# A wkv recurrence over two halves of 128 tokens, with one renewal of the state

**Trace summary.** The page is one execution under the profiler, slowest core; times in us unless marked ns, Lnnn a source line. Parts: engine busy times, 40 slices in busy tenths (PEclk is TensorE's granted clock), DMA queues, the critical chain, the costliest instruction groups (busy, mean ns, idle before and its releaser), DMA issues.

```text
span 1561.6 us, 21530 instructions
## 1 busy us (share of the span) xinstructions
PE 1491.0 (95%) x8432; PEld 952.6 (61%) x8433; DVE 463.7 (30%) x835; ACT 233.8 (15%) x469; POOL 22.0 (1%) x69
## 2 busy tenths in 40 slices
PE   6999999999989999999899999999999999999998
PEld 3766775544445444444585657777768564777775
DVE  1355544411111111111453422111144472211112
ACT  1231002300000000000313430000031052100001
POOL 2000000000000000000000000000000000000000
PEclk9999999999999999999999999999999999999999
DMA  9665523899999999999999050444276933144420
GB/s 370 219 258 217 220 110 141 341 404 423 422 417 393 426 426 426 427 427 424 407 402 351 19 222 30 162 162 161 81 264 246 397 116 108 55 162 162 161 81 27
DMA packets 89962, 400.82 MB, mean 257 GB/s; under 512 B 7040, under 2 KB 12288, under 8 KB 63264
## 3 DMA queue, kind: packets, MB, share of 16 engines
q1 hardware_dynamic: 89888, 399.73, 64.6%
HBM read 398.66 MB, written 1.05 MB: 256 GB/s over the span
## 4 chain that ended last, share of the span: by engine, by line
PE 76%; DMA 9%; DVE 7%; issue 3%; DVEq 3%; ACT 1%; SPq 0%; ACTq 0%
PE psum L1358 20%; PE psum L1027 13%; PE psum L1371 10%; DMA ring<-in_moe_up 6%; PE psum L1173 4%; PE psum L637 4%; PE psum L1321 4%; PE psum L1015 2%; DMA arena<-in_w_mod 2%; PE psum L760 2%; PE psum L1206 2%; DMA ring<-in_ada_w 1%; PE psum L566 1%; PE psum L1191 1%; DVE arena L1903 1%
## 5 line engine op out<-in xcount | busy, mean ns | idle before, releaser
L1027 PE MATMUL psum<-ring,arena 128*64 128x256 f32 (+1 forms) x2240 | 306.0, 426 | 18.8 <-DMA ring<-in_moe_up 8.2
L1358 PE MATMUL psum<-arena,ring 128*128 128x256 f32 x1408 | 311.3, 379 | 0.3
L1358 PEld LDWEIGHTS psum<-arena,ring 128*128 128x128 f32 x1408 | 267.1, 190 | 54.3 <-issue 19.8
L1027 PEld LDWEIGHTS psum<-ring,arena 128*64 128x64 f32 x2240 | 162.8, 137 | 170.5 <-issue 77.1
L1371 PE MATMUL psum<-ring,arena 128*128 128x512 f32 x352 | 157.9, 592 | 0.0
L2052 DVE TENSOR_SCALAR arena<-psum,cols 128x256 f32<-128x256 f32 x44 | 23.9, 544 | 323.3 <-PE psum L1358 323.3
L1173 PE MATMUL psum<-arena,ring 128*128 128x256 f32 x512 | 112.2, 380 | 1.5 <-DVE arena L1461 1.5
L1371 PEld LDWEIGHTS psum<-ring,arena 128*128 128x128 f32 x352 | 66.9, 190 | 66.3 <-issue 63.6
L1173 PEld LDWEIGHTS psum<-arena,ring 128*128 128x128 f32 x512 | 96.8, 190 | 16.6 <-issue 3.6
L1816 DVE TENSOR_TENSOR arena<-psum,arena 128x256 f32<-128x256 f32 x32 | 13.6, 425 | 252.1 <-PE psum L1027 252.1
L2392 ACT ACTIVATE arena<-arena 128x256 f32<-128x256 f32 x44 | 18.3, 416 | 415.8 <-DVE arena L2058 415.8
(11 more groups left out here) (383 smaller groups left out, 1238.7 us busy)
## 6 DMA issues: line engine op xcount, KB each, us to landing
ring<-in_moe_gate SPq DMA_DIRECT2D x28, 2048.0 KB, 19.4
ring<-in_moe_up SPq DMA_DIRECT2D x28, 2048.0 KB, 17.8
ring<-in_moe_down SPq DMA_DIRECT2D x28, 2048.0 KB, 18.1
arena<-in_w_mod SPq DMA_DIRECT2D x32, 1024.0 KB, 10.0
ring<-in_ada_w SPq DMA_DIRECT2D x12, 2048.0 KB, 10.4
ring<-in_w_qkv SPq DMA_DIRECT2D x12, 2048.0 KB, 15.0
ring<-in_w_ffn_gate SPq DMA_DIRECT2D x10, 2048.0 KB, 8.0
ring<-in_w_ffn_up SPq DMA_DIRECT2D x10, 2048.0 KB, 12.6
```

Of the source, the lines that this page charges most:

```text
L1027: ins = mm(bank[b][o, 0:n], lhsT, w[:, half * n:(half + 1) * n], start=first, stop=last, tile_position=(0, 64 * half))
L1358: last = mm(b[:, k * TOK:(k + 1) * TOK], sl[k][2][:, c, j * P:(j + 1) * P], hTd[:, c, :], start=(c == 0), stop=(c == DC - 1))
```

**Timings so far.**

| what | before |
|---|---|
| time, median of 3 runs | 1554.64 us (1552.86 to 1556.13) |
| the profiled execution: its time, its span | 1563.66 us, 1561.6 us |
| TensorE matmul busy in the span | 1491.0 us (95%) x8432 |
| VectorE busy in the span | 463.7 us (30%) x835 |
| DMA queue 1: share of 16 engines | 64.6% |
| chain that ended last, by engine | PE 76%; DMA 9%; DVE 7% |

**Computes.**

```python
def step(state, inp):
    r_t, w_t, k_t, v_t, a_t, b_t = inp
    sa = jnp.einsum('bhvk,bhk->bhv', state, a_t)
    state = (state * w_t[:, :, None, :] + sa[..., None] * b_t[:, :, None, :]
             + v_t[..., None] * k_t[:, :, None, :])
    return state, jnp.einsum('bhvk,bhk->bhv', state, r_t)
_, y = lax.scan(step, s0, seq)          # 256 steps, s0 = 0
```

**Change tried.** The four decay sums of 64 tokens are still scanned one by one, but the first chunk of each half is shifted by its own end value, so that decays are centred at the middle of a half of 128 tokens. The masks keep whole triangles of 128 by 128. The second chunk of a half gets the first chunk's share by a product of `gram` with the first chunk's U (`p_first_half`) in place of a state. The state is made once, from the first half, and is read once by the second. The order of the steps between the levels and behind the inverse changes with it. The loops of `y_v` and `y_u` change places.

```diff
@@ -154,6 +154,7 @@
         powh = small[:, 38:40]
         fcol = small[:, 40:48]
         dend = small[:, 48:64].rearrange("p (m c) -> p m c", m=NM)
+        dstate = small[:, 72:76]
         silc = small[:, 64:72]
         spare = small[:, 72:80]
         half_sq = small[:, 88:92]
@@ -473,8 +474,8 @@
                 nc.gpsimd.affine_select(out=t_, in_=ones[:, :], compare_op=cmp, fill=0.0, base=0,
                                         pattern=[[1, P]], channel_multiplier=-1).then_inc(S("upper_made"), 1)
             pool.wait_ge(S("upper_made"), 3)
-            nc.gpsimd.tensor_tensor(mask_ar[:, 0, :], bones[:, :], upper[:, :], ALU.mult).then_inc(S("masks_made"), 1)
-            nc.gpsimd.tensor_tensor(mask_ar[:, 1, :], bones[:, :], upper_inc[:, :], ALU.mult).then_inc(S("masks_made"), 1)
+            nc.gpsimd.tensor_copy(mask_ar[:, 0, :], upper[:, :]).then_inc(S("masks_made"), 1)
+            nc.gpsimd.tensor_copy(mask_ar[:, 1, :], upper_inc[:, :]).then_inc(S("masks_made"), 1)
             g(nc.gpsimd.memset(keep[:, :], 1.0))
             nc.gpsimd.memset(keep[:, :].rearrange("p (c t) -> p c t", t=CH)[:, :, 0:1], 0.0)\
                 .then_inc(S("masks_made"), 1)
@@ -802,13 +803,21 @@
                               tokv[:, T, h * HD:(h + 1) * HD], start=(h == 0), stop=False, skip_group_check=True)
                 last.then_inc(S("pv_done"), 1)
 
-            def p_state(c):
-
-                ps = slice(64 * (c % 2), 64 * (c % 2) + 64)
-                pe.wait_ge(S("state_ready"), c)
+            def p_state():
+
+                pe.wait_ge(S("state_ready"), 1)
                 for m in range(NM):
-                    last = mm(bank[7][ps, m * P:(m + 1) * P], arT[:, 0, m, c * CH:(c + 1) * CH],
-                              Mst[:, m, :], start=False, stop=False, skip_group_check=True)
+                    last = mm(bank[7][:, m * P:(m + 1) * P], arT[:, 0, m, P:TOK], Mst[:, m, :], start=False, stop=False,
+                              skip_group_check=True)
+                last.then_inc(S("p_state"), 1)
+
+            def p_first_half(T):
+
+                pe.wait_ge(S("u_ready"), 2 * T + 1)
+                for h in range(8):
+                    last = mm(bank[7][64:128, h * HD:(h + 1) * HD], gram[0:64, T * 8 + h, 64:128],
+                              U[0:64, T, h * HD:(h + 1) * HD], start=False, stop=False, skip_group_check=True,
+                              tile_position=(0, 64))
                 last.then_inc(S("p_state"), 1)
 
             def u_of(c):
@@ -821,37 +830,35 @@
                               start=True, stop=True, tile_position=(ps.start, ps.start))
                 last.then_inc(S("u_done"), 1)
 
-            def d_state(c):
-
-                T, ps = c // 2, slice(64 * (c % 2), 64 * (c % 2) + 64)
-                pe.wait_ge(S("u_ready"), c + 1)
+            def d_state():
+
+                pe.wait_ge(S("u_ready"), 2)
                 for m in range(NM):
                     fs = slice(m * P, (m + 1) * P)
-                    mm(bank[2][:, fs], tokb[ps, T, fs], U[ps, T, fs], start=True, stop=False)
-                    last = mm(bank[2][:, fs], tokk[ps, T, fs], tokv[ps, T, fs], start=False, stop=True)
+                    mm(bank[2][:, fs], tokk[:, 0, fs], tokv[:, 0, fs], start=True, stop=False)
+                    last = mm(bank[2][:, fs], tokb[:, 0, fs], U[:, 0, fs], start=False, stop=True)
                 last.then_inc(S("ds_done"), 1)
 
             def y_v(T):
 
                 b = bank[5 + T]
-                for hh in range(2):
-                    for m in range(NM):
+                for m in range(NM):
+                    for hh in range(2):
                         h = 2 * m + hh
                         mm(b[64 * hh:64 * hh + 64, m * P:(m + 1) * P], tokv[:, T, h * HD:(h + 1) * HD],
                            gram[:, T * 8 + h, 384:512], start=(m == 0), stop=False, skip_group_check=True)
 
-            def y_state(c):
-                T = c // 2
+            def y_state():
+
                 for m in range(NM):
-                    o = m * P + (c % 2) * CH
-                    last = mm(bank[5 + T][:, o:o + CH], Mst[:, m, :], arT[:, 1, m, c * CH:(c + 1) * CH],
-                              start=False, stop=False, skip_group_check=True)
+                    last = mm(bank[6][:, m * P:(m + 1) * P], Mst[:, m, :], arT[:, 1, m, P:TOK], start=False, stop=False,
+                              skip_group_check=True)
                 last.then_inc(S("y_state"), 1)
 
             def y_u(T):
                 pe.wait_ge(S("u_ready"), 2 * T + 2)
-                for hh in range(2):
-                    for m in range(NM):
+                for m in range(NM):
+                    for hh in range(2):
                         h = 2 * m + hh
                         last = mm(bank[5 + T][64 * hh:64 * hh + 64, m * P:(m + 1) * P], U[:, T, h * HD:(h + 1) * HD],
                                   gram[:, T * 8 + h, 128:256], start=False, stop=True, skip_group_check=True)
@@ -861,22 +868,21 @@
             v_terms(0)
             y_v(0)
 
-            inverse(1, ((lambda: u_of(0),), (lambda: d_state(0),),
-                        (lambda: p_state(1), lambda: y_state(1)), (lambda: u_of(1),),
-                        (lambda: d_state(1), lambda: y_u(0))))
-            pe.wait_ge(S("xt_ready"), 24)
-            pe.wait_ge(S("pb_ready"), 2)
-            v_terms(1)
+            def second_terms():
+
+                pe.wait_ge(S("pb_ready"), 2)
+                v_terms(1)
+                p_state()
+
+            inverse(1, ((lambda: u_of(0),), (lambda: p_first_half(0),), (lambda: u_of(1),),
+                        (d_state, lambda: y_u(0)), (second_terms,)))
+            u_of(2)
             y_v(1)
-            p_state(2)
-            y_state(2)
-            u_of(2)
+            p_first_half(1)
+            y_state()
             fill(1)
-            d_state(2)
+            u_of(3)
             fill(1)
-            p_state(3)
-            y_state(3)
-            u_of(3)
             pe.wait_ge(S("routed"), 1)
             pe.wait_ge(S("levels_made"), 3)
             for c in range(DC):
@@ -1520,6 +1526,10 @@
             for m in range(NM):
                 d(V.tensor_tensor_scan(out=cum[:, m, :], data0=keep[:, :], data1=sw[:, m, :], initial=0.0,
                                        op0=ALU.mult, op1=ALU.add))
+            d(V.tensor_copy(dend, cum.rearrange("p m (c t) -> p m c t", t=CH)[:, :, :, CH - 1:CH].squeeze(3)))
+            first = cum.rearrange("p m (s c t) -> p m s c t", s=NT, t=CH)[:, :, :, 0, :]
+            d(V.tensor_tensor(first, first, dend[:, :, 0:2 * NT:2].unsqueeze(3).broadcast_to([P, NM, NT, CH]), ALU.subtract))
+            d(V.tensor_tensor(dstate, dend[:, :, 1], dend[:, :, 2], ALU.add))
             d.to(V.tensor_tensor(sw, cum, sw, ALU.subtract), "cum_done")
 
             dve.wait_ge(S("a_ready"), 4)
@@ -1540,7 +1550,6 @@
             dve.wait_ge(S("kk_norm"), 1)
             d(V.tensor_tensor(kkn, kkn, tmp1, ALU.mult))
             dve.wait_ge(S("exps_done"), 3)
-            d(V.tensor_copy(dend, eL.rearrange("p m (c t) -> p m c t", t=CH)[:, :, :, CH - 1:CH].squeeze(3)))
             d(V.tensor_tensor(tmp1, kkn, aT, ALU.mult))
             dve.wait_ge(S("lora_done"), 6)
             d(V.scalar_tensor_tensor(out=arT[:, 0], in0=kkn, scalar=-1.0, in1=sw, op0=ALU.mult, op1=ALU.mult))
@@ -1605,15 +1614,11 @@
                 dve.wait_ge(S("u_done"), c + 1)
                 d.to(V.tensor_copy(U[ps, c // 2, :], bank[2][ps, :]), "u_ready")
 
-            def state_of(c):
+            def state_of():
                 for m in range(NM):
-                    d(V.tensor_scalar(DCm[:, m, :], bones[:, :], dend[:, m, c:c + 1], None, ALU.mult))
-                dve.wait_ge(S("ds_done"), c + 1)
-                ds = bank[2].rearrange("p (m v) -> p m v", m=NM)
-                if c > 0:
-                    d(V.tensor_tensor(Mst, Mst, ds, ALU.add))
-                    ds = Mst
-                d.to(V.tensor_tensor(Mst, ds, DCm, ALU.mult), "state_ready")
+                    d(V.tensor_scalar(DCm[:, m, :], bones[:, :], dstate[:, m:m + 1], None, ALU.mult))
+                dve.wait_ge(S("ds_done"), 1)
+                d.to(V.tensor_tensor(Mst, bank[2].rearrange("p (m v) -> p m v", m=NM), DCm, ALU.mult), "state_ready")
 
             def y_of(T):
                 dve.wait_ge(S("y_done"), T + 1)
@@ -1652,11 +1657,9 @@
 
             inverse(0)
             pb_of(0)
-            inverse(1, ((lambda: u_of(0),), (lambda: state_of(0),), (lambda: pb_of(1),), (lambda: u_of(1),),
-                        (lambda: state_of(1), lambda: y_of(0))))
-            pb_of(2)
+            inverse(1, ((lambda: u_of(0),), (lambda: pb_of(1),), (lambda: u_of(1),),
+                        (state_of, lambda: y_of(0)), (lambda: pb_of(2),)))
             u_of(2)
-            state_of(2)
             pb_of(3)
             u_of(3)
             y_of(1)
@@ -2165,6 +2168,7 @@
```

(1 more changed line is left out.)

**After the run.** Change in run time: -0.26%.

| what | before | after |
|---|---|---|
| median of 20 runs each | 1555.75 us (1552.73 to 1559.66) | 1552.39 us (1548.76 to 1556.63) |
| ratio after/before | | 0.9974 (95% interval 0.9965 to 0.9983) |
| the recorded execution: time, span | 1563.66 us, 1561.6 us | 1553.28 us, 1551.4 us |

The change makes the kernel faster by 0.26%, 3.4 us by the medians and 2.6 to 5.4 us by the interval. The two recorded traces differ by 10.2 us, three times as much, since the recorded execution of before was 8 us slower than its median. A difference of 3 us can't be read from one pair of spans. It has to be read by stages.

A forecast was written before the change was run, and what follows sets the result against it. In the recurrence TensorE and VectorE were taken to alternate on one chain, the experts' loop to be load-held. Savings of 5.7 and 1.4 us, about 7 us, gave 1547.5 us, range 1542.5 to 1552.0 us.

The forecast's parts named there:

- The chain behind the second inverse: Steps after the second inverse, TensorE and VectorE taking turns: 9.3 us in place of 15.05 us, 5.7 us less.
- the value products that came to stand there (`y_v`): Products staying on the chain behind the second inverse, priced at about 1.3 us.
- The levels of the second inverse: Between the inverse's levels, state renewal and state products give way to cheaper steps, level 4 gains work: about 1.4 us less.
- The added work of the decay preparation on VectorE: Decay preparation gains about 1 us of VectorE, taken to be hidden under TensorE's feature products.
- the whole stream starts earlier by the same amount: Experts' loads wait for buffers and steps behind the recurrence, so the saving there, about 7 us, lasts to the end.
- the load limit: The experts' loop is held by its loads, with the DMA engines at 1.01 and 426 GB/s.

**Why the prediction was right on the recurrence and wrong on the time.**

The forecast was 1547.5 us (1542.5 to 1552.0), 7 us less, from a recurrence that is 7 us shorter and a rest that is as long as before. The measured 1552.39 us lies just above the range, and 3.4 us faster is half of what was forecast. **The recurrence gave 8.6 us; the main cause of what is missing is that TensorE's untouched experts' loop became 3.6 us longer, 453.59 against 450.03 us, since the change made TensorE's program 65 instructions shorter and the loop now stands where TensorE stops inside its products.**

- The chain behind the second inverse was priced at 9.3 us in place of 15.05 us. It measured 9.03 us. Right; only the value products that came to stand there (`y_v`) were priced too high, 1.3 us for 1.02 us.
- The levels of the second inverse were to lose 1.4 us: one state renewal and two state products out, a cross product, `v_terms` and a later renewal in. From the first product of the inverse to the end of its waits it went from 29.48 to 28.57 us, 0.9 us less, the same within 0.01 us in all four traces of each kernel. Even of that, `y_u` of the first half, which now lies on its chain, gave some 0.5 us by another cause (below). So the term was sized at 1.4 us and came to about 0.4 us, an estimate from 0.9 and 0.5 us.
- The added work of the decay preparation on VectorE was taken to be hidden. Right: from the feature products at 110.27 us to the gram products it was 19.68 us before (129.95 us), and it is 19.68 us after (109.85 to 129.53 us).
- Not priced at all: the loops of `y_v` and `y_u` changed places, so that products next to each other write the two halves of the columns in turn. The 16 pieces of a `y_u` took 1.52 us before, at the full clock (2.4 GHz, a granted clock of 1.00), and take 1.05 us now; those of a `y_v` 1.51 and 1.02 us. Such products stand at four places of the recurrence.
- The recurrence saves 8.6 us over four traces of each kernel, from the first product of the inverse to the gather, 1.5 us more than the sum of the terms, and partly by luck. The change of loops made up for the second inverse. Another 0.9 us lie in the first inverse, whose code didn't change (29.85 to 31.56 us before, 29.49 to 29.99 us after); some 0.4 us of them are TensorE's clock, which in one trace of before stood at its lower level (1.2 GHz) for 3.4 us there. The rest of it has no shown cause.
- The step that failed: "the whole stream starts earlier by the same amount", and with it the whole saving was to reach the end. The loads did start earlier (the first load that waits for the output projection by 10.6 us in the recorded pair). But the stage that they feed grew by 3.6 us, of its own. The suspicion that the load limit took the gain back falls: TensorE waits for loads in the loop for 8.2 and 10.2 us before and 9.2 and 9.3 us after. With half of each expert's loads left out in both kernels no product waits for a load, and the loop was still longer with the change (439.11 against 433.97 us, one trace each); stops with no shown cause were 5.8 us in it, against 0.2 us. With empty instructions that put the changed kernel's loop back at its old place, it took 450.32 us again. With 191 empty instructions at the start of the kernel before, it took 458.56 us and stopped after 17 products of the first expert, just as the changed kernel does.

That the stops hang on the fetching of TensorE's instructions is shown by the traces; why some fetches stop it is argued. All 24 such stops of the eight traces end 1.2 to 1.8 us after a packet of the instruction queue has landed. The page of the kernel before counts 60 packets of 16.4 KB on that queue for a program of 15465 instructions, some 256 instructions each. 191 forward and 65 back differ by 256, and both gave stops at the same products. The Trainium skill, page "Runtime: NRT & Kernel Launch", section "Instruction fetch mechanics", says that an engine's instruction memory is refilled in blocks of 16 KiB, 256 instructions, and that a taken branch to a block that isn't there must wait for it. The packets and the shift agree with that, and each of the first twelve experts does jump over an unused inner loop. The same section calls the cost of crossing a block mostly hidden. The traces agree for most blocks, as 21 or 22 packets land in the first 205 us of the loop and 0 to 6 of them have a stop behind them; but those that have one cost 0.3 to 2.5 us each. No run here removed the jumps.

The sum of the stages is 8.6 us less in the recurrence, 3.6 us more in the experts' loop, 1.4 us more ahead of the recurrence (means 142.66 and 144.05 us, without the kernel that had empty instructions there) and 1.0 us less behind the experts, thus 4.6 us less, inside the measured 2.6 to 5.4 us. The 1.4 and the 1.0 us are differences of the granted clock between the executions that were traced. With half of the time at the lower level taken off, an estimate, the way to the recurrence is 140.3 to 140.5 us before and 140.0 to 140.4 us after, and what follows the experts is 805.8 and 806.2 us in the mean. The recurrence then saves 8.2 us and the whole 4.4 us. Nothing in these traces says that the change makes the clock fall more often.

**What to carry to other kernels.**

A saving that is priced from the chain of waits can come out and still not arrive whole, though nothing after it is touched: here a shorter program alone moved a later loop and cost it 3.6 us. Compare the later stages of two traces by marks, look for a row "issue" that grew, and see whether its stops stand at the same product in each execution and behind a packet of the instruction queue. One recorded execution can be 8 us off its median, so the stages of several are compared before a difference of 3 us is explained.

**What the runs showed of the hardware.**

- TensorE's speed in untouched code depends on where that code stands in the program: the loop took 450.03 us, and 458.56 us for the same instructions moved by 191, with stops of up to 2.5 us at fixed places.
- Each of the 24 stops in the eight traces ends 1.2 to 1.8 us after a packet of 16.4 KB has landed on the instruction queue. Most such packets cost nothing: of 21 or 22 in the first 205 us of the loop, 0 to 6 have a stop behind them.
- Empty instructions on TensorE that each raise a semaphore are issued one every 0.15 us: 191 at the start took until 29.94 us and moved the first product from 10.33 to 30.30 us; 66 ahead of the loop cost 1.8 us beyond a wait of 1.4 us.
- Products of 64 columns that alternate between the two halves of the columns took 1.05 us per 16 pieces, against 1.52 us when the halves were done one after the other.
